# Half of the 32x32 squares copied by ScalarE, and the feed-forward order interleaved by block of tokens

**Profile.** The page is one execution under the profiler, slowest core; times in us unless marked ns, Lnnn a source line. Parts: engine busy times, 40 slices in busy tenths (PEclk is TensorE's granted clock), DMA queues, the critical chain, the costliest instruction groups (busy, mean ns, idle before and its releaser), DMA issues.

```text
span 1879.7 us, 25033 instructions
## 1 busy us (share of the span) xinstructions
PE 1873.1 (100%) x8980; PEld 1572.9 (84%) x8980; DVE 1573.3 (84%) x3073; ACT 1094.8 (58%) x1812; POOL 153.8 (8%) x193
## 2 busy tenths in 40 slices
PE   9999999999999999999999999999999999999999
PEld 7888998888888898888888888888888888888887
DVE  8987789888998868988798877698879887858886
ACT  6554876555655586655555556555555555656553
POOL 1110030000000013000000014100000000600000
PEclk9999999999999999999999999999999999999999
DMA  7755535655566553655465545356555654535552
GB/s 276 252 201 178 201 127 192 222 189 170 200 226 213 169 191 123 215 200 192 162 227 198 201 147 186 111 182 202 202 166 199 204 202 152 181 115 196 205 190 90
DMA packets 97931, 350.25 MB, mean 186 GB/s; under 512 B 10896, under 2 KB 12304, under 8 KB 97552
## 3 DMA queue, kind: packets, MB, share of 16 engines
q1 hardware_dynamic: 95328, 340.13, 53.7%
q10 hardware_dynamic: 2448, 8.53, 1.3%
q0 software_dynamic: 32, 0.00, 0.0%
HBM read 347.57 MB, written 1.05 MB: 185 GB/s over the span
## 4 chain that ended last, share of the span: by engine, by line
PE 95%; DVE 3%; ACT 1%; issue 0%; DMA 0%; SPq 0%; POOL 0%; DVEq 0%; ACTq 0%
PE ps_gu L480 18%; PE ps_gu L482 18%; PE ps_gu L481 18%; PE ps_acc L480 10%; PE ps_acc L482 10%; PE ps_acc L481 10%; PE ps_gu L738 1%; PE ps_gu L740 1%; PE ps_gu L739 1%; PE ps_acc L500 1%; DVE sb_wl L1944 1%; PE ps_tr L480 0%; PE ps_tr L481 0%; PE ps_tr L482 0%; PE ps_gu L1086 0%
## 5 line engine op out<-in xcount | busy, mean ns | idle before, releaser
L480 PE MATMUL ps_gu<-sb_wh,sb_xh 128*128 128x512 f32 (+2 forms) x1592 | 620.5, 390 | 0.3 <-DVE sb_wl L1941 0.3
L482 PE MATMUL ps_gu<-sb_wh,sb_xl 128*128 128x512 f32 (+2 forms) x1592 | 617.1, 388 | 0.0
L481 PE MATMUL ps_gu<-sb_wl,sb_xh 128*128 128x512 f32 (+2 forms) x1592 | 616.7, 387 | 0.0
L2012 DVE STREAM_TRANSPOSE sb_scratch<-sb_scratch 32x128 f32<-32x128 f32 x1280 | 387.5, 303 | 24.8
L1269 ACT ACTIVATE sb_wh<-sb_raw,sb_const 128x512 fp32r<-128x512 f32 x344 | 247.2, 719 | 228.0 <-PE ps_acc L482 162.1
L1944 DVE TENSOR_TENSOR sb_wl<-sb_raw,sb_wh 128x1024 fp32r<-128x1024 f32 (+2 forms) x296 | 352.4, 1222 | 22.1 <-ACT sb_wh L1273 19.6
L480 PEld LDWEIGHTS ps_gu<-sb_wh,sb_xh 128*128 128x128 f32 x1592 | 299.0, 188 | 59.9 <-issue 1.4
L482 PEld LDWEIGHTS ps_gu<-sb_wh,sb_xl 128*128 128x128 f32 x1592 | 298.9, 188 | 60.0
L481 PEld LDWEIGHTS ps_gu<-sb_wl,sb_xh 128*128 128x128 f32 x1592 | 299.1, 188 | 58.4
L1939 DVE SCALAR_TENSOR_TENSOR sb_wl<-sb_raw,sb_const,sb_wh 128x512 fp32r<-128x512 f32 x344 | 257.4, 748 | 80.4 <-ACT sb_wh L1270 80.4
L1273 ACT ACTIVATE sb_wh<-sb_raw 128x1024 fp32r<-128x1024 f32 (+2 forms) x296 | 296.6, 1041 | 34.9 <-PE ps_acc L482 20.3
(11 more groups left out here) (286 smaller groups left out, 1548.8 us busy)
## 6 DMA issues: line engine op xcount, KB each, us to landing
sb_raw<-stream SPq DMA_DIRECT2D x620, 512.0 KB, 4.3
sb_raw<-stream SPq DMA_DIRECT2D x8, 416.0 KB, 3.5
sb_raw<-stream SPq DMA_DIRECT2D x8, 390.0 KB, 3.4
sb_scratch<-stream SPq DMA_DIRECT2D x6, 512.0 KB, 8.6
sb_gpost<-post_gains ACTq DMA_DIRECT2D x6, 512.0 KB, 7.3
sb_params<-params ACTq DMA_DIRECT2D x2, 1128.5 KB, 8.4
sb_scratch<-gain_rows ACTq DMA_DIRECT2D x4, 512.0 KB, 6.4
sb_raw<-stream SPq DMA_DIRECT2D x4, 384.0 KB, 3.4
```

The source lines that it names most:

```text
L480: pe.matmul(out, xh, wh, start=start, stop=False)
L481: pe.matmul(out, xh, wl, start=False, stop=False)
L482: return pe.matmul(out, xl, wh, start=False, stop=stop)
L2012: v = vec.transpose(square(m.hid_t, units, tokens), square(m.hid, tokens, units))
```

**Timings so far.**

- median of 3 runs: 1881.11 us (1880.78 to 1881.37)
- the profiled execution: its own time: 1881.28 us
- its span, from first to last instruction: 1879.7 us
- TensorE busy: 1873.1 us, 8980 matmuls
- VectorE busy: 1573.3 us
- ScalarE busy: 1094.8 us
- GpSimd busy: 153.8 us
- bytes moved by DMA: 350.25 MB, mean 186 GB/s
- granted TensorE clock: 1.000

**Computes.**

```python
def swiglu(x, w_gu, w_down):
    g, u = jnp.split(x @ w_gu, 2, axis=-1)
    return (jax.nn.silu(g) * u) @ w_down
...
f = swiglu(rms_norm(x, ffn1_pre_g[l]), ffn1_w_gu[l], ffn1_w_down[l])
x = x + 0.5 * rms_norm(f, ffn1_post_g[l])
```

**Patch.** Two things are changed, both in the feed-forward parts.

First, `turn_squares` on VectorE now begins with one instruction that transposes the upper two quarters of the hidden columns, all 32x32 squares of four groups of 64 columns, each square in place on its partitions, into a new buffer `m.squares`. Eight of the sixteen instructions remain, for the other half. ScalarE then moves the squares from `m.squares` to their partitions in `m.hid_t` with eight copies at the head of `both_high`. It waits for these copies (`moved`) and for VectorE's eight (`squared`) before it rounds.

Second, from chunk 2 to chunk 9, TensorE's order in a turn becomes: gate and up of A, down of A for the chunk before, gate and up of B, down of B for the chunk before. Chunk 1 keeps the old order. The orders of ScalarE and VectorE stay as they were, apart from the copies.

```diff
--- before.py
+++ after.py
@@ -234,6 +234,8 @@
         self.hid_done = [Signal(nc, f"hidden_done_{t}") for t in two]
         self.turned = [Signal(nc, f"last_hidden_turned_{t}") for t in two]
         self.squared = Signal(nc, "hidden_squares_turned")
+        self.in_place = Signal(nc, "hidden_squares_turned_in_place")
+        self.moved = Signal(nc, "hidden_squares_copied")
         self.both_high = Signal(nc, "hidden_high_both")
         self.both_low = Signal(nc, "hidden_low_both")
         self.last_high = [Signal(nc, f"last_hidden_high_{t}") for t in two]
@@ -296,6 +298,7 @@
         self.mg = self.carve(0, 2, D)
         self.s = self.carve(2048, 2, CW)
         self.hid = self.carve(2560, 2, CW)
+        self.squares = self.carve(3072, 2, CW)
         self.hid_t = self.carve(3584, 2, CW)
         self.hh = self.fr[:, 0:1024].rearrange("p (t n) -> p t n", t=4)
         self.hl = self.fr[:, 1024:2048].rearrange("p (t n) -> p t n", t=4)
@@ -443,6 +446,11 @@
 
     blocks = a.rearrange("p t (i n) -> p (t i) n", i=2)
     return blocks[32 * of_partitions:32 * of_partitions + 32, :, 32 * of_columns:32 * of_columns + 32]
+
+
+def upper_groups(a):
+
+    return a.rearrange("p t (i n) -> p (t i) n", i=2)[:, :, 64:128]
 
 
 def by_head(a, n):
@@ -661,10 +669,14 @@
             gate_up(f, j, t, q)
 
     def steady(f):
-        for j in range(1, LAST):
+        for t in range(2):
+            units(f, 1, t, 0, 4)
+        for t in range(2):
+            down(f, 0, t, 0)
+            down(f, 0, t, 1)
+        for j in range(2, LAST):
             for t in range(2):
                 units(f, j, t, 0, 4)
-            for t in range(2):
                 down(f, j - 1, t, 0)
                 down(f, j - 1, t, 1)
 
@@ -1312,7 +1324,16 @@
         go(m.hh[:, hidden_place(LAST, t), :], m.tr[t][:, 0:CW], ACT.Copy).then_inc(*s.last_high[t].up())
 
     def both_high(f, j):
-        act.wait_ge(*s.squared.at(squared_count(f, j)))
+        n = squared_count(f, j)
+        act.wait_ge(*s.in_place.at(n))
+        if n > 1:
+            act.wait_ge(*s.both_low.at(n - 1))
+        for units in range(2, 4):
+            for tokens in range(4):
+                a = go(square(m.hid_t, units, tokens), square(m.squares, tokens, units), ACT.Copy)
+        a.then_inc(*s.moved.up())
+        act.wait_ge(*s.moved.at(n))
+        act.wait_ge(*s.squared.at(n))
         go(m.hh[:, both_places(j), :], m.hid_t, ACT.Copy).then_inc(*s.both_high.up())
 
     def load_gain(e):
@@ -2007,7 +2028,8 @@
 
         for t in range(2):
             vec.wait_ge(*s.hid_done[t].at(11 * f + j + 1))
-        for units in range(4):
+        vec.transpose(upper_groups(m.squares), upper_groups(m.hid)).then_inc(*s.in_place.up())
+        for units in range(2):
             for tokens in range(4):
                 v = vec.transpose(square(m.hid_t, units, tokens), square(m.hid, tokens, units))
         v.then_inc(*s.squared.up())
@@ -2015,6 +2037,7 @@
     def both_low(f, j):
         vec.wait_ge(*s.both_high.at(squared_count(f, j)))
         places = both_places(j)
+        vec.wait_ge(*s.moved.at(squared_count(f, j)))
         tt(m.hl[:, places, :], m.hid_t, m.hh[:, places, :].bitcast(F32), ALU.subtract).then_inc(*s.both_low.up())
 
     def last_low(f, t):
```

**Estimate beforehand.** TensorE was taken to bound the kernel; 56 stalls of 0.60 us gave 33.6, less 0.4 for a wait that goes, 33.2 in sum: 1914 us, range 1902 to 1940.

**After the run.** Run time went up by 1.4%.

The changed kernel takes 1908.7 us (median of 4 runs, 1908.36 to 1908.96) against 1881.03 for the kernel before, measured beside it: a ratio of 1.0145, 95% interval 1.0133 to 1.0157, 27.7 us slower.

What follows compares the result with a forecast made beforehand.

Steps and rivals of the forecast that it cites:

- The bound: In the feed-forward turns TensorE is the bound and nothing stalls; at most 6.6 us of open gaps to win.
- The cover against the chain: Between gate and up of B and down of A: cover 8.16 us, VectorE's chain lets down start at 8.65.
- The size of the stall: At down of A: starts 0.49 us late, 0.11 more lost behind it, 0.60 us per turn.
- X: Time of VectorE's new 128-partition, 256-element transpose: 0.44 us, between 0.303 and 0.75.
- How often: Down of A waits in turns 3 to 9 of eight feed-forward parts, 56 times, 33.6 us in all.
- never in turn 2: Down of A for chunk 1 has 10.88 us of cover over 8.65, so TensorE does not wait there.
- The wait at 31.94: TensorE's start 0.42 us late in the first feed-forward part should go, saving 0.4 us.
- ScalarE: Eight copies in `both_high`, 0.32 us each, 2.56 together; rounding ends at 7.22 before VectorE's 7.90, so they cost nothing.
- Rival B: ScalarE becomes last before `both_low` if a copy exceeds 0.40 us; at 0.50, 1966 us; chance 0.10.
- C: No stall at down of A if VectorE's transposes take 0.49 us less than counted; 1881 us; chance 0.05.
- D: Stalls in each turn drop TensorE's granted clock to the 1.2 GHz level; 2100 us; chance 0.02.
- E: Less VectorE traffic shortens TensorE's matmul step by 0.002, giving 9 us, only without a stall; chance 0.03.

Runs made afterwards that it cites:

- the copies alone: Changed kernel with TensorE's `steady` order as it was before, the squares still copied by ScalarE: 1880.39 us, ratio 0.9996.
- `both_low` ahead: Changed kernel with VectorE making `both_low` before its third split instead of behind it: 1880.37 us, ratio 0.9997.
- one transpose less: Changed kernel with seven small transposes on VectorE instead of eight in every chunk but the first: 1890.23 us, ratio 1.0049.
- 1.235 with `both_low` ahead: Kernel before with TensorE's new order, sixteen VectorE transposes, no copies, and `both_low` before the third split: 1992.56 us, ratio 1.0594.
- The order alone: Kernel before with only TensorE's new `steady` order, sixteen VectorE transposes and no ScalarE copies: 2177.95 us, ratio 1.1582.
- the kernels with more copies: Changed kernel with two, then four, more ScalarE copies ahead of the eight: 1911.29 us, ratio 1.016, and 1947.78 us, ratio 1.0354.

**Why the prediction was right.**

The forecast was 1914 us, slower by 33; measured are 1908.7 and 27.7.

**The bound.** That TensorE had nothing to win in the turns held: the copies alone, which free VectorE, change nothing, and neither does the changed kernel once its chain fits.

**The cover against the chain.** The mechanism is shown from both sides. Shortening the chain takes the loss away (`both_low` ahead: all of it; one transpose less: 0.33 for 0.31), lengthening it adds what it should (2.56 late with sixteen transposes, 2.57 expected; 1.235 with `both_low` ahead, 1.25 expected). 8.16 us of cover is exact: down of A could have started at 143.52.

**The size of the stall.** This is the term that was off: 0.60 per turn forecast, 0.48 measured. I had `both_low` ready at 8.59; it was ready at 8.45. Of the 0.14, 0.07 is X: the duration was right (0.44 forecast, 0.445 measured), but the next transpose starts 0.37 after it, and I should have put the distance of starts into the sum and not the duration. The other 0.07 is the eight transposes, 2.49 to the next instruction where I had 2.56. The step from `both_low` to TensorE was 0.05, not 0.06. On the other side, the loss behind the stall is 0.15 over the whole of down of A and not only the 0.11 of its first step. 0.34 + 0.15 = 0.49.

**How often.** Turns 3 to 9 of each part: 56 waits, as forecast. There was one more, which the prediction had ruled out with "never in turn 2": in turn 2 of the first part (0.61 late at 42.98). For turn 2 I had VectorE's chain start right behind gate and up of B, but in turn 1 VectorE comes from behind: in the second part `hidden` of B starts 2.3 us behind the silu of B (314.83 against 312.56). There ScalarE is last all the same, and the low part comes 10.37 us after gate and up of B, as forecast (10.42), against 10.88. In the first part VectorE is further behind, and TensorE waits. The order alone shows this place plainly (3.2 to 4.6 late). The wait at 31.94 of the earlier trace rows is gone, as forecast. The sum by the measured terms: 56 x 0.48 = 26.9; 0.15 for the one turn in which VectorE has a further instruction in the chain (on `sb_trig`, at 421.87); 0.7 for the wait in turn 2 of the first part; less 0.5 for the wait of the earlier trace rows. That is 27.2, of 27.7.

**ScalarE.** A copy takes 0.307 (0.32 forecast, between the row and my bound), the eight 2.54 (2.56). They cost nothing, with 0.73 us to spare; the kernels with more copies show where that ends. Rival B was one step of 0.1 us per copy away. These copies have neither a bias nor a scale in a pointer operand. For an ACTIVATE with both as immediates the Trainium skill ("ScalarE: Activation LUTs", "Rules for kernel authors") gives 186 ns and 0.833 ns per element, measured on tiles of 128 partitions. That is an estimate of 0.29 us for 128 elements, and the trace's 0.307 on 32 partitions is close to it.

**The rivals.** C (no stall) didn't happen, but one transpose less and an exchange of two steps bring it about. D (the clock falls) didn't happen in the changed kernel, with stalls of 0.34 at a clock of 1.00. It is real nonetheless: 90 us of the order alone. E (a shorter step between matmuls with a calmer VectorE) is out: the copies alone leave it at 0.2267. In the signs I was wrong in the open idle, 0.33 forecast against 0.19 (10.8 in 57), for the same reason as with the stall.

No version here beats the kernel before. The two that match it differ by less than their intervals.

**What to carry to other kernels.**

When TensorE is the bound, judge a new order by the cover that each dependent chain keeps, in matmuls times their step, and set it against the time from the last input to the ready operand on the slow engine, instruction by instruction in its queue order; relieving that engine by 166 us did not help when the chain was 0.3 us too long for the place to which the wait had moved. If a chain is barely too long, look for unrelated work that is queued inside it: here one weight split, moved behind the urgent instruction, took the whole loss of 27.7 us back. And add up such a chain by the distances of starts, with a duration only for its last instruction.

**What the runs showed of the hardware that was not expected.**

- A wait that ends almost on time isn't free. With a start only 0.02 late, the next matmul came 0.34 behind instead of 0.227, and the twelve of down took 2.87 instead of 2.72 us.
- Stalls of 2.56 us in every turn brought the granted clock to the 1.2 GHz level for seven matmuls (0.54 over 3.7 us), 1.6 us a turn. Stalls of 1.24 in every turn did not (1.00). Of two single stalls of 2.51 us one did and one did not, and so with two of 2.08 and 2.07; why, no run here shows. A stall of 2.56 that took the clock along cost 4.3 us in all.
- One transpose of 128x256 in place takes 0.445 us and lets the next start after 0.37; one of 32x128 takes 0.30. It does eight times the squares in one and a half times the time.
- A VectorE instruction that ran beside GpSimd's 128x512 TENSOR_TENSOR on `sb_params` took about 1 us longer. In the changed kernel one of 0.75 took 1.78 (at 559.31), in the order alone 1.75 (at 639.34), and with `both_low` ahead there `both_low` took 1.75 instead of 0.69 (at 586.01). It costs time only where the chain has no slack: the last two are in turns whose down of A was 1.0 to 1.1 later than in the others. That GpSimd is the cause is read from the times and wasn't tested.
